# A hybrid attention block on eight cores: w_out cast during its load, products between scores spread by ScalarE's load, early loads in pieces, zeros by GpSimd

### What does this kernel compute?

```python
u = rms_norm(x, norm_g)
aq, ak, av, ag, bq, bk, bv, bg, gm = split(u @ w_in)     # 2048 x 10752
# branch A: 8 heads, two softmax maps of 64 dims each, ALiBi, values of 128
p = softmax(aq @ ak.T / 8 - slope * abs(i - j))          # for both maps
oa = rms_norm((p[0] - lam * p[1]) @ av) * 0.8 * silu(ag)
# branch B: 8 query heads, 2 key/value heads of 128, RMS-normalised q and k, 2-D rotary
ob = softmax(rope(bq) @ rope(bk).T / sqrt(128)) @ bv * silu(bg)
ga, gb = sigmoid(split(gm))
h = x + (ga * (oa @ w_proj_a) + gb * (ob @ w_proj_b)) @ w_out
out = rms_norm(h, final_g)
```

### What does the change do?

w_out is no longer copied to a bf16 buffer in DRAM during the attention (16 DMAs of 1 MB of f32 each, behind the first ring loads after the fourth) and read back; it is loaded with the cast straight to SBUF on GpSimd's queue, the first quarter late in the gate stage and the other three after its last product. In the first seven heads the products between scores are handed out one matmul at a time, so that TensorE's sum keeps step with an estimate of ScalarE's; the heads from the eighth on keep quarters (and halves of pv). The loads of v0 and v1 are in four pieces of 1 MB, vb is loaded at once, v1's pieces wait for x tiles 0 to 3 and the first ring loads for tiles 4 and 5; the order of the first stage's products follows. The position rows of q and k are zeroed by GpSimd, with 4-row loads on top, in place of loads of 64 rows.

```diff
+T_EXP, T_MM = 1.22, 0.2157
+T_ACT = {"g": 1.86, "gB": 1.86, "kB": 0.6, "qB": 0.6, "n": 0.8, "r": 1.25}
+def width(x):
+    return 0.5 if x[0] == "pv" else 1.0
 def rows_of_program():
...
-        steps = [(x, p) for x in order for p in range(2 if x[0] == "pv" else 4)]
         for u in range(units):
-            rows.append(("A" if hh < 8 else "B", hh % 8, u))
-            parts.append(steps[u * len(steps) // units:(u + 1) * len(steps) // units])
+            act += T_EXP + sum(T_ACT.get(x[0], 0.0) for x in (done[i - 1] if i else []))
+            act += sum(T_ACT[a[0]] for a in (aux[i - 1] if i else []))
+            pe += 2 * T_MM
+            goal = (u + 1) * len(quarters) // units
+            while at < len(steps) and (at < 16 * quarters[goal - 1][0] + quarters[goal - 1][1] if goal and hh >= 7 else
+                                       hh < 7 and (u == units - 1 or pe + T_MM / 2 < total_pe * act / total_act)):
+                x, k = steps[at]
+                pe += width(x) * T_MM
...
 def stage0_order():
...
-        if nb % 4 == 3:
-            out.append(("k", 0, nb // 4))
-            if nb < 15:
-                out.append(("q", 0, nb // 4))
-        if nb >= 6:
-            out.append(("v1", nb - 6))
-    return out + [("v1", nb) for nb in range(10, 16)]
+        if nb >= 4:
+            out.append(("v1", nb - 4))
+        if nb in (7, 9, 11, 15):
+            out.append(("k", 0, (7, 9, 11, 15).index(nb)))
+        if nb in (8, 10, 12):
+            out.append(("q", 0, (8, 10, 12).index(nb)))
+    return out + [("v1", nb) for nb in range(12, 16)]
...
     def gpsimd_program(eng):
...
-        for half in range(2):
-            eng.dma_start(out=WV[0][half], ...)
-        pool.wait_ge(*of("xb", 0))
+        for q in range(4):
+            values_weights(0, q)
         eng.dma_start(out=TMP[:, 0:8192].bitcast(BF16), in_=wvb_d[:, :]).then_inc(*up("dvb", 0, 16))
-        pool.wait_ge(*of("xb", 2))
+        for q in range(4):
+            pool.wait_ge(*of("xb", q))
+            values_weights(1, q)
+        pool.wait_ge(*of("xb", 4))
         ring(0)
+        pool.wait_ge(*of("xb", 5))
         ring(1)
-        pool.wait_ge(*of("xb", 5))
-        for half in range(2):
-            eng.dma_start(out=WV[1][half], ...)
-        pool.wait_ge(*of("xb", 10))
         eng.dma_start(out=CID, in_=cid_d[:, :]).then_inc(*up("dcid", 0, 16))
         for m in range(2):
-            eng.dma_start(out=QX[m][64:128, :], in_=qaug_d[:, :]).then_inc(*up("daug", ("q", m), 16))
-            eng.dma_start(out=KX[0][m][64:128, :], in_=kaug_d[:, :]).then_inc(*up("daug", 0, 16))
+            eng.memset(QX[m][64:128, :], 0.0).then_inc(*up("mz", ("q", m)))
+            eng.memset(KX[0][m][64:128, :], 0.0).then_inc(*up("mz", ("k", m)))
...
         for i in range(4, len(WORDER)):
             ring(i)
-            if i < 20:
-                ob, c_ = (i - 4) // 4, slice((i - 4) % 4 * 2048, ((i - 4) % 4 + 1) * 2048)
-                eng.dma_start(out=wob_d[ob][:, c_], in_=wout_d[ob][:, c_]).then_inc(*up("dwc", ob if i % 4 == 3 else (ob, i), 16))
...
+            if WORDER[i] == ("yz", 1, 3):
+                for q in range(4):
+                    eng.dma_start(out=WO[0][q], in_=wout_d[0][:, q * 2048:(q + 1) * 2048].rearrange(
+                        "p (k c) -> p k c", k=4)).then_inc(*up("dwo0", q, 16))
+        pool.wait_ge(*of("pj", ("z", 63)))
+        eng.dma_start(out=VR[:, 0:8192], in_=wout_d[1]).then_inc(*up("dwo1", 0, 16))
+        eng.dma_start(out=VR[:, 8192:16384], in_=wout_d[2]).then_inc(*up("dwo2", 0, 16))
+        eng.dma_start(out=KXR, in_=wout_d[3]).then_inc(*up("dwo3", 0, 16))
```

More of the change, by code:

```diff
@@ L35 @@
         "nm", "ve", "ex", "em", "sq", "ln", "rs", "gt", "fn",
-        "sm", "xb", "vd", "kv", "ns", "wn", "sg", "oc", "qd", "ep", "kp", "rp", "sw", "ro", "mm", "mg", "ad", "rd",
-        "dc0", "dc1", "dng", "drope", "dcid", "dv0", "dv1", "dvb", "daug", "dk1", "dwx", "dwc", "dfg", "dlast",
+        "sm", "xb", "vd", "kv", "ns", "wn", "sg", "oc", "qd", "ep", "kp", "rp", "sw", "ro", "mm", "mg", "ad", "rd", "mz",
+        "dc0", "dc1", "dng", "drope", "dcid", "dv0", "dv1", "dvb", "daug", "dk1", "dwx", "dfg", "dlast",
         "dt0", "dt1", "dt2") \
@@ L103, in fill_order @@
     return [[x for x in row if x] for row in out]
+T_EXP, T_MM = 1.22, 0.2157
+T_ACT = {"g": 1.86, "gB": 1.86, "kB": 0.6, "qB": 0.6, "n": 0.8, "r": 1.25}
+AUX_LAG = 3
+def width(x):
+    return 0.5 if x[0] == "pv" else 1.0
 def rows_of_program():
     rows, parts = [], []
-    for hh, order in enumerate(fill_order()):
-        units = 64 if hh < 8 else 32
-        steps = [(x, p) for x in order for p in range(2 if x[0] == "pv" else 4)]
-        for u in range(units):
-            rows.append(("A" if hh < 8 else "B", hh % 8, u))
-            parts.append(steps[u * len(steps) // units:(u + 1) * len(steps) // units])
@@ L115, in rows_of_program @@
-    return rows, parts
-ROWS, PARTS = rows_of_program()
+    done, aux = [[] for _ in range(768 + 12)], [[] for _ in range(768 + 12)]
+    order = fill_order()
+    for hh, head in enumerate(order):
+        branch, h = ("A", hh) if hh < 8 else ("B", hh - 8)
+        units = 64 if branch == "A" else 32
+        steps = [(x, k) for x in head for k in range(16)]
+        total_act = units * T_EXP + sum(T_ACT.get(x[0], T_ACT["n"] if x[0] == "pv" and x[1] < 64 else 0.0)
+                                        + (T_ACT["r"] if x[0] in ("kB", "qB") else 0.0) for x in head)
+        total_pe = units * 2 * T_MM + sum(width(x) * T_MM for x, k in steps)
+        quarters = [(n, k) for n, x in enumerate(head) for k in ((8, 16) if x[0] == "pv" else (4, 8, 12, 16))]
+        act = pe = 0.0
+        at = 0
+        for u in range(units):
+            i = len(rows)
+            rows.append((branch, h, u))
+            act += T_EXP + sum(T_ACT.get(x[0], 0.0) for x in (done[i - 1] if i else []))
+            act += sum(T_ACT[a[0]] for a in (aux[i - 1] if i else []))
+            pe += 2 * T_MM
+            mine = []
+            goal = (u + 1) * len(quarters) // units
[3 more added lines that the diff above has]
+                pe += width(x) * T_MM
+                at += 1
+                if mine and mine[-1][0] == x:
+                    mine[-1] = (x, mine[-1][1], k + 1)
+                else:
+                    mine.append((x, k, k + 1))
+                if k == 15:
+                    done[i].append(x)
+                    if x[0] == "pv" and x[1] < 64:
+                        aux[i + AUX_LAG].append(("n", x[1]))
+                    elif x[0] in ("kB", "qB"):
+                        aux[i + AUX_LAG].append(("r", x))
+            assert at == len(steps) or u < units - 1
+            parts.append(mine)
@@ L119 @@
+    return rows, parts, done, aux
+ROWS, PARTS, DONE, AUX = rows_of_program()
 NR = len(ROWS)
-AUX_LAG = 3
-DONE = [[x for x, p in parts if p == (1 if x[0] == "pv" else 3)] for parts in PARTS] + [[] for _ in range(12)]
 DONE_ROW = {x: i for i, names in enumerate(DONE) for x in names}
[L124 to L130, removed]
@@ L172, in place_banks @@
     for i in range(NR):
-        for x, p in PARTS[i]:
-            if x[0] != "pv" and p == 0:
+        for x, lo, hi in PARTS[i]:
+            if x[0] != "pv" and lo == 0:
                 take(x, DONE_ROW[x] + (3.0 if x[0][0] == "g" else 2.0))
@@ L244, in program @@
     out_d = nc.dram_tensor("out", [S, D], F32, kind="ExternalOutput").ap()
-    wob_d = nc.dram_tensor("w_out_bf", [4, 128, KC * 512], BF16, kind="Internal").ap()
     stack = ExitStack()
@@ L365, in wait_bank, with project @@
                 pe.wait_ge(*of("sw", b[1]))
-        def project(x, part):
+        def project(x, lo, hi):
             key = (x[0], x[1])
-            if part == 0:
+            if lo == 0:
                 wait_bank(x)
@@ L375, in project @@
             w = WKB1 if key == ("kB", 1) else W4[:, WSLOT[key]]
-            for kc in range(4 * part, 4 * part + 4):
+            for kc in range(lo, hi):
                 r = eng.matmul(PS[BANK[x]][:, :], lhsT=w[:, kc, :], rhs=u_tokens(kc, x[2] * BS, BS),
                                start=(kc == 0), stop=(kc == KC - 1))
-            if part == 3:
+            if hi == KC:
                 r.then_inc(*up("pj", x))
@@ L389, in values, with weights_by_values @@
             r.then_inc(*up("pj", x))
-        def weights_by_values(J, part):
-            if part == 0:
+        def weights_by_values(J, lo, hi):
+            if lo == 0:
                 pe.wait_ge(*of("dt%d" % (2 * J % 3), 2 * J))
@@ L396, in weights_by_values @@
                     pe.wait_ge(*of("oc", J - 1))
-            for kb in range(8 * part, 8 * part + 8):
+            for kb in range(lo, hi):
                 v = VR4[:, J // 8 + 1, kb, :] if J < 64 else VB4[:, (J - 64) // 32, kb, :]
                 r = eng.matmul(PS[7][:, 0:256], lhsT=v, rhs=WT[J % 3][:, kb, :], start=(kb == 0), stop=(kb == NB - 1))
-            if part == 1:
+            if hi == NB:
```

(72 more changed lines are left out.)

### What does the profiler show before the change?

One profiled execution on the slowest core, in us unless ns is written; L12 is line 12 of the kernel. 1 busy time (PEld: TensorE's weight loads), 2 busy tenths in 40 slices (PEclk: granted clock), 3 DMA queues, 4 the chain that ended last, 5 costly groups with the idle time before them and its releaser, 6 DMA issues.

```text
span 2627.3 us, 35563 instructions; the slowest of 8 cores (2576.5 to 2627.3 us)
## 1 busy us (share of the span) xinstructions
PE 2265.0 (86%) x11501; PEld 1134.7 (43%) x11728; DVE 1225.7 (47%) x2141; ACT 1232.4 (47%) x2396; POOL 93.1 (4%) x170
## 2 busy tenths in 40 slices
PE   1489878688868888769888999899999999999998
PEld 0245444344434444334344554444444444444443
DVE  1132566576756777765656666622212212112343
ACT  1131667587867888766556777731111111111222
POOL 0000000000000000000000000000000000000000
PEclk9799999899989999989899999999999999999999
DMA  9983685856667455458568998854444444446173
GB/s 152 117 183 82 104 110 100 97 97 106 111 89 121 89 105 105 73 97 132 97 118 129 153 151 150 149 117 81 81 75 73 72 79 80 81 73 225 63 220 133
DMA packets 598243, 293.71 MB, mean 112 GB/s; under 512 B 569520, under 2 KB 569904, under 8 KB 590768
## 3 DMA queue, kind: packets, MB, share of 16 engines
q1 hardware_dynamic: 574544, 203.73, 40.7%
q0 software_dynamic: 23520, 87.70, 21.4%
HBM read 219.68 MB, written 25.17 MB: 93 GB/s over the span
## 4 chain that ended last, share of the span: by engine, by line
PE 54%; DMA 13%; DVE 12%; issue 10%; ACT 8%; SPq 1%; DVEq 1%; ACTq 0%
DMA wt<-p 10%; PE psA L497 8%; PE psB L497 8%; PE psB L377 8%; ACT p L603 5%; PE psB L387 4%; PE psA L556 4%; PE psB L556 4%; PE psB L515 4%; PE psA L515 4%; PE psB L399 3%; PE psA L437 3%; PE psA L459 2%; DVE p L754 2%; DMA u<-p 2%
## 5 line engine op out<-in xcount | busy, mean ns | idle before, releaser
L603 ACT ACTIVATE p<-psA 128x1024 bf16<-128x1024 f32 x768 | 780.5, 1019 | 385.1 <-DMA wt<-p 135.6
L377 PE MATMUL psB<-u,wr 128*128 128x512 bf16 x2537 | 659.8, 384 | 20.7 <-ACT tmp L631 11.4
L437 PE MATMUL psA<-kx,qx 128*128 128x512 bf16 (+5 forms) x1207 | 319.7, 353 | 114.6 <-ACT p L603 114.2
L377 PEld LDWEIGHTS psB<-u,wr 128*128 128x128 bf16 x2624 | 253.7, 98 | 308.3 <-issue 37.7
L497 PE MATMUL psB<-u,wr 128*128 128x512 bf16 x1004 | 225.0, 379 | 3.7 <-DVE p L801 2.7
L497 PE MATMUL psA<-u,wr 128*128 128x512 bf16 x1005 | 225.2, 379 | 1.0
L437 PEld LDWEIGHTS psA<-kx,qx 96*128 96x128 bf16 (+1 forms) x1216 | 114.7, 99 | 230.4 <-issue 144.5
L758 DVE TENSOR_TENSOR p<-p 128x2048 bf16<-128x2048 bf16 x128 | 156.9, 1225 | 13.3
L497 PEld LDWEIGHTS psB<-u,wr 128*128 128x128 bf16 x1024 | 100.1, 98 | 123.0 <-issue 2.7
L497 PEld LDWEIGHTS psA<-u,wr 128*128 128x128 bf16 x1024 | 100.2, 98 | 120.6
L603 ACT ACTIVATION_READ_ACCUMULATOR p<-psA 128x1 f32 x768 | 150.6, 196 | 0.0
(11 more groups left out here) (180 smaller groups left out, 2694.7 us busy)
## 6 DMA issues: line engine op xcount, KB each, us to landing
wr<-w_in POOLq DMA_DIRECT2D x105, 512.0 KB, 5.4
wt<-x SPq DMA_DIRECT2D x16, 1024.0 KB, 6.7
wr<-w_proj POOLq DMA_DIRECT2D x32, 512.0 KB, 5.3
u<-x SPq DMA_DIRECT2D x10, 1024.0 KB, 6.6
out<-u SPq DMA_DIRECT2D x9, 1024.0 KB, 8.6
w_out_bf<-w_out POOLq DMA_DIRECT2D x16, 512.0 KB, 9.1
wt<-p SPq DMA_TRANSPOSE x256, 4.4
vr<-w_out_bf SPq DMA_DIRECT2D x2, 2048.0 KB, 21.3
```

Of the source, the lines that this page charges most:

```text
L377: r = eng.matmul(PS[BANK[x]][:, :], lhsT=w[:, kc, :], rhs=u_tokens(kc, x[2] * BS, BS), start=(kc == 0), stop=(kc == KC - 1))
L437: return eng.matmul(ps[:, c0:c1], lhsT=QX[m][0:hi, q0:q0 + 128], rhs=KX[h % 2][m][0:hi, k0 + c0:k0 + c1], **flags)
L603: eng.activation(out=dst[:, half * 1024:(half + 1) * 1024], in_=pair(i), func=AF.Exp, scale=float(scale), accum_out=asum(T, m, half)).then ...
```

### How fast was the old version?

| what | value |
|---|---|
| time, median of 3 runs | 2653.42 us (2632.15 to 2706.71) |
| the profiled execution | 2629.29 us, span of its slowest core 2627.3 us |
| spans of the 8 cores | 2576.5 to 2627.3 us |
| busy on that core | TensorE 2265.0 us (86%), ScalarE 1232.4 us (47%), VectorE 1225.7 us (47%) |
| chain that ended last | TensorE 54%, DMA 13%, VectorE 12%, issue 10%, ScalarE 8% |
| of it, DMA transposes of weights (wt<-p) | 10% |
| exponentials (line 603) | 768, 1019 ns each, 780.5 us in all |
| first stage, attention, gates, output product | about 0 to 271, 271 to 1700, 1700 to 2398, 2398 to 2627 us |

### Did it help?

New time over old: 0.9707, so faster.

The change makes the kernel faster: 2551.89 us as the median of 4 runs (from 2543.91 us) against 2642.78 us (from 2626.90 us) for the kernel before on the same chip, a ratio of 0.9707 with a 95% interval of 0.9664 to 0.9749, or 66 to 89 us. In some executions of most kernels here one die is disturbed and its cores run at a lower granted clock; such executions count in the medians but are left out of all ratios.

What follows compares the result with a forecast made beforehand. The prediction saw idle waits as the limit, with neither ScalarE nor TensorE full in the attention. It summed 25 + 65 + 10 - 8 = 92 us off some 2635 us to 2543 us, range 2490 to 2615 (8 in 10).

Steps and rivals of the forecast that it cites:

- main mechanism: Attention, heads 0 to 4: w_out copies landing beside weight transposes keep ScalarE less busy; removing them saves 65 us.
- The copies cost some 65 us of the attention: Attention: about 530 us raised from some 70.5 to 82.7 us busy of 100 on ScalarE, counted as 65 us saved.
- the ring loads' share: Attention: part of the 78 us slowdown may be the ring loads', which stay, so only 65 us was counted.
- its 78 us: Attention: full saving if ScalarE's busy time rises from some 70.5 to 82.7 us of 100 over about 530 us.
- Handing out products by ScalarE's load brings 10 us: Attention: spreading products by ScalarE's load saves 10 us; head 7 and branch B keep the old steps.
- 65 + 10: Attention: 65 us saved by removing the w_out copies plus 10 us by handing out products by ScalarE's load.
- The first stage loses a gap of 41.2 us and gets 10 to 15 us of small waits back: 25 us: First stage: v1 in four pieces removes most of TensorE's one long wait, shorter waits come instead; 25 us saved.
- The reason given: First stage: a transpose of x cannot get past a large cast load, hence the 41.2 us gap.
- At the end, w_out as 4 MB a quarter comes late: 8 us: Output product: three quarters of w_out read 4 MB instead of 2 MB, against about 24 us of products; 8 us lost.
- The way to no gain: Ring loads hold the transposes, nothing saved in front, w_out takes 36 us a quarter against 24, three times: 2671 us.

### Why was the prediction right?

The time was forecast at 2543 us and came out at 2551.89, inside 2490 to 2615. Its main mechanism was right, and it is the main cause of the outcome: **the w_out copies, 1 MB each and let go right behind the ring loads, held up the DMA transposes of weights in the first heads, and ScalarE waited for those.** With the copies alone put back into the changed kernel the time was that of the kernel before (ratio 0.9987, 0.9943 to 1.0031), and the first seven heads took 765.8 us instead of 681.6. With the copies alone taken out of the kernel before, the ratio was 0.9731 (0.9662 to 0.9800), beside 0.9707 for the whole change; the seven heads fell from 754.7 to 680.1 us, 75 us, and ScalarE's waits for transposes from 270 to 960 us fell from 75.4 to 0.1 us (medians of the cores), while its waits for scores did not fall. Head 6, which had no copies beside it before either, went only from 97.8 to 96.9 us.

- *The copies cost some 65 us of the attention, since ScalarE was busy 70.5 us of 100 beside them and 82.7 us after their end.* Right: 73 us between the kernels before and after, 75 us with this one part alone. The prediction took off 13 us for the ring loads' share in the slowdown; without that, its 78 us was closer.
- *Handing out products by ScalarE's load brings 10 us.* Too large: with the old spread put back into the changed kernel heads 0 to 6 took 683.1 us instead of 681.6, and the ratio was 0.9713. On the slowest cores ScalarE waited less for scores with the new spread (60.3 us instead of 96.2) and nearly as much more for transposes (32.9 us instead of 2.1). Why the transposes are later under the new spread was not tried; in its trace two ring loads follow one another by 4.9 us, in that of the old spread by 6.3 us. That 65 + 10 came so near to the 73 us of these heads is luck: the first term was too small by about as much as the second was too large.
- *The first stage loses a gap of 41.2 us and gets 10 to 15 us of small waits back: 25 us.* The gap did go, but 41.2 us was the draw of one core, the slowest of the profiled execution. On the eight cores of the kernel before TensorE's longest wait from 100 to 140 us was 12.6 to 41.2 us, and in two later runs with the same order of loads 8.7 to 30.0 and 4.9 to 35.7 us. The first exponential came 17 us earlier than before, but two runs of the same first stage lie 14 us apart (258.7 and 245.0 us); over all runs new and old loads differ by 8 us in the median, and their ranges overlap. So a term of about 8 us is the most that can be read off, and it is not shown. The reason given, that a transpose cannot get past a large cast load, is open too: the longest transpose of x took 24.2 to 49.8 us on the cores before, and with the loads in pieces still 21.3 to 26.3 us. The step that failed is reading the size of an irregular wait off one core.
- *At the end, w_out as 4 MB a quarter comes late: 8 us.* The size was right, 10 us (229.5 to 239.6), the path was not. TensorE never waited for w_out there; beside the casting loads the tiles of x took 28.7 us instead of 13.3 to land, VectorE waited up to 15 us for them, and TensorE for the banks that VectorE frees. On the slowest core that was 8.1 us of waits, and 2.8 us for matmuls at the lower clock behind one of them. With w_out read back as bf16, the output product took 229.5 us again.
- *The way to no gain: transposes are held by the ring loads, which stay.* Partly so: beside a ring load a transpose still takes 8.0 us in the changed kernel, against 4.3 us with nothing beside it. That mostly fits in the buffers, and little time is lost.

Why a copy behind a ring load costs so much more than its bytes was tested by moving it. Put back into the changed kernel in 64 pieces of 256 KB, one a tile, the same copies cost heads 0 to 6 nothing (682.0 us); in the old pieces of 1 MB but two tiles away from the ring loads they cost some 14 us on the cores with even numbers and 68 us on the odd ones (40 us at the median, 721.5 us); behind the ring loads, 84 us. A transpose beside a copy and a ring load took 17.0, 8.4 and 7.0 us in the median when they were bunched, apart and paced. What the buffers cover can be read off the trace: on core 2 of the changed kernel ScalarE wrote again into the buffer of a transpose 9.3 us after its issue in the median, 6.0 to 12.8 us for nine tenths of the 96 of the first six heads (its waits included). 17 us is beyond that and stalls ScalarE; 7 us is mostly within. Of the 96, 14 to 16 a core took over 9.3 us with the copies bunched, 20 to 23 on the odd and 5 to 9 on the even cores with them apart, 2 to 4 with them paced. So both the bunch and the size of a piece count; why the size costs on the odd cores above all stays open. The Trainium skill (DMA: Bandwidth & Descriptors, Queues, rings and completion order) says that each DMA engine takes turns between the queues it has work for, packet by packet. The latencies here agree with such sharing; no run shows the turns.

The three parts are not additive. Without the w_out part, the rest of the change brought nothing (ratio 0.9987), though its first exponential came 12 us earlier than in the kernel before: heads 0 to 6 gave 11 us of that back (765.8 us against 754.7). That the new spread is worse beside the copies would explain it, but was not tried. The zeros by GpSimd were not tried alone either; the first exponential with zeros and old loads (251.7 us) lies between two runs with neither changed (245.0 and 258.7 us), so no effect shows.

### What carries over to other kernels?

Look at the longest landings of small DMAs that an engine depends on, not their median, and compare them with the time that their buffers cover: here the median transpose was 4.4 us before and after, and the cost was in those of 11 to 31 us. Large background transfers cost most where they are let go together with other loads: 16 MB of copies cost 84 us right behind the ring loads and, in the same pieces, 40 us at the median when kept apart; cut small and let go by the pace of the work they were free, and kept the fast plain loads at the end that the change gave up. A gap that is read off the slowest core is the worst draw of an irregular wait: look at the same wait on other cores before it goes into a sum.

### What did the runs show of the hardware?

- The cores were not alike. In the kernel after the change the first exponential came at 230.0 to 236.5 us on the cores with even numbers and at 246.9 to 249.4 us on the odd ones; in the kernel before it was the other way round, 262.3 to 271.0 us on the even and 248.8 to 255.1 us on the odd ones, so it is not that one kind of core is slower. With the copies of 1 MB kept apart from the ring loads, heads 0 to 6 took 691.5 to 700.3 us on the even cores and 742.8 to 756.3 us on the odd ones, with the same program. The Trainium skill (HBM Reference, Specifications (TRN2)) says that the two cores of a domain share the bandwidth of their memory; no run here shows that this is what sets odd and even apart.
- The GB/s of a profile count a casting load by what it writes. At the start of the output product the slices of after showed 131 to 282 GB/s while w_out was cast from f32 beside the tiles of x, and those of before 318 to 449 GB/s with w_out as bf16. From 2306 to 2350 us the packets of after add up to 6.3 MB for the three quarters of w_out, their size as bf16, and 3.5 MB of other data; counted as f32, as it is read, w_out is 12.6 MB, and the rate 365 GB/s, against 392 in before from 2397 to 2434 us. So the tiles of x came late beside twice the bytes of w_out to read, not beside much slower DMA engines.
